# Transformer block pair on one core: the second token half of the output projection six pieces behind the first, latent and first query block in one run with the half eight behind, two more high-part buffers

### What is the reference?

```python
# end of the first block
merged = jax.nn.sigmoid(ga) * (ya @ w_branch_a[i]) + jax.nn.sigmoid(gb) * (yb @ w_branch_b[i])
mix_out = merged @ w_out[i]
ple = jax.nn.sigmoid(x @ w_ple_gate[i]) * (p[i] @ w_ple[i])
x = layer_norm(DEEPNORM_ALPHA * x + mix_out + ple, ln_g[i], ln_b[i])
...
# start of the second block
mod = cond @ w_mod[l] + b_mod[l]
shift_m, scale_m, gate_m, shift_f, scale_f, gate_f = [m[:, None, :] for m in jnp.split(mod, N_MOD, axis=-1)]
h = rms_norm_2(x, g_mix_norm[l]) * (1.0 + scale_m) + shift_m
proj = h @ w_in
q_lat, kv_lat, k_rope, fq, fk, fv, f_logit, gate_a, gate_b = split_cols(proj, IN_SPLIT_SIZES)
```

### Which lines change?

The second half of `wo0 wo1` follows six pieces behind (before: four). `c0` and `fq` become one run whose second half follows eight behind, that is, the first half does all of both blocks and then the second half (before: `c0` alone with four behind, `fq` with none). Two more buffers for high parts, `hl_more`, lie in the place of `att` until block `g0`; until then a piece's high part has eight buffers and not six. The transposes and the row work are hung on other steps: the second half of the merged rows is turned at step 4 of `wo` (before: 1), the first half of `h` at step 12 of `wo` (before: after the run), the second half of `h` at step 6 of the new run (before: step 2 of `c0`). Six matmuls of the identity ahead of `c0` go away.

```diff
--- before.py
+++ after.py
@@ -142,6 +142,7 @@
         pos_att = pos[0]
         att = place("att", [128, 2, 768])
         assert base + pos[0] <= nc.sbuf_usable_end
+        hl_more = place("hl_more", [128, 2, 1024], F32R, at=pos[0])
         pL = place("pL", [128, 2, 2, 256], F32R, at=pos_att)
         p_raw = place("p_raw", [128, 2, 256], at=pos_att + 4096)
         aln = place("aln", [128, 2, 1024], at=L1_at)
@@ -299,7 +300,7 @@
         nloads, npieces = len(loads), len(pieces)
 
 
-        BEHIND = (("bb0 bb1", 4), ("wo0 wo1", 4), ("c0", 4), ("om0 om1", 3), ("wp0 wp1", 4))
+        BEHIND = (("bb0 bb1", 4), ("wo0 wo1", 6), ("c0 fq", 8), ("om0 om1", 3), ("wp0 wp1", 4))
         run_of, steps_of, pe_at, begun, used = {}, {}, {}, {}, {}
         for name in order:
             names, lag = next((r for r in BEHIND if name in r[0].split()), (name, 0))
@@ -324,8 +325,15 @@
         bank_of = {name: 2 * (n % 2) for n, name in enumerate(order)}
         two_before = {name: order[n - 2] if n > 1 else None for n, name in enumerate(order)}
 
+        more_until = blocks["g0"][0]
+        hi_buf = [g % (NH + 2) if g < more_until else (g - npieces + 4) % NH for g in range(npieces)]
+        hi_before = [max((q for q in range(g) if hi_buf[q] == hi_buf[g]), default=None) for g in range(npieces)]
+        last_more = max(g for g in range(more_until) if hi_buf[g] >= NH)
+
         def hi_of(g):
-            return hl[:, (g - npieces + 4) % NH, 0:2 * pieces[g][2]].rearrange("p (k n) -> p k n", k=2)
+            b = hi_buf[g]
+            v = hl[:, b, :] if b < NH else hl_more[:, b - NH, :]
+            return v[:, 0:2 * pieces[g][2]].rearrange("p (k n) -> p k n", k=2)
 
 
         def ring_pair(i):
@@ -523,9 +531,9 @@
                 aux_tokens("mT", 0, "v")
             if name == "wo1":
                 aux_tokens("mT", 1, "v")
+                aux_tokens("hT", 0, "v")
                 aux(("mod", 9), "v")
-                aux_tokens("hT", 0, "v")
-            if name == "c0":
+            if name == "fq":
                 aux_tokens("hT", 1, "a")
             if name == "om1":
                 aux_tokens("mT2", 0, "v")
@@ -635,7 +643,7 @@
         ready_with, at_piece = [], 0
         for t, halves in (step for v in steps_of.values() for step in v):
             first = at_piece
-            while at_piece < npieces and (at_piece < NH or used[at_piece - NH] < t) and all(
+            while at_piece < npieces and (hi_before[at_piece] is None or used[hi_before[at_piece]] < t) and all(
                     freed_by(q) <= t for q in range(pieces[at_piece][0] - NS + 1)):
                 at_piece += 1
             assert all(g < at_piece for g, m in halves), t
@@ -787,6 +795,7 @@
 
             def load_early(q):
                 if q == "shared":
+                    w.wait_ge(pe_w, both(last_more))
                     e.dma_start(w_shared, D["w_route_2"]).then_inc(shared_in, 16)
                 else:
                     load_expert(q)
@@ -1140,14 +1149,9 @@
                 spread_tokens("hT", m, lambda m, j: R[:, m, 128 * j:128 * j + 128], DIAG, lambda m, j0: w.wait_ge(xn_set, m + 1))
 
             project("bb0", L0, l_ready("ybT"), {9: lambda: merged_turn(0)})
-            project("wo0", L1, l_ready("mT"), {1: lambda: merged_turn(1)})
+            project("wo0", L1, l_ready("mT"), {4: lambda: merged_turn(1), 12: lambda: h_turn(0)})
             mod_sum(9)
-            h_turn(0)
-            w.wait_ge(*evacuated(two_before["c0"], 0))
-            for n in range(6):
-                mm(PS[bank_of["c0"]][:, 0:128], ident[:, :], ident[:, :], True, True)
-            project("c0", L0, h_ready, {2: lambda: h_turn(1)})
-            project("fq", L0, h_ready)
+            project("c0", L0, h_ready, {6: lambda: h_turn(1)})
             project("fk", L0, h_ready)
             for m in range(2):
                 b = take(("lT", m))
@@ -1539,8 +1543,8 @@
                             w.wait_ge(xt_in[g], 16)
                             act(L0[:, 0, 2 * g:2 * g + 2, :], XTF[:, 2 * g:2 * g + 2, :], ACT.Copy).then_inc(x_hi, 1)
                         w.wait_ge(*((halves_in[i], 16) if g in (0, 2) else (slot_sem[i % NS], slot_at[i])))
-                        if g >= NH:
-                            w.wait_ge(pe_w, both(g - NH))
+                        if hi_before[g] is not None:
+                            w.wait_ge(pe_w, both(hi_before[g]))
                         act(hi_of(g), view, ACT.Copy).then_inc(hi, 1)
                         if g > 3:
                             side.step(STEPS)
@@ -1658,36 +1662,39 @@
                 square(0, 0)
                 square(0, 1)
 
-            def roots():
-                square_root(0)
-                ln_square(1)
-
-            project("wo0", at={2: first_rows, 7: lambda: ln_square(0), 8: first_squares, 9: roots})
+            project("wo0", at={5: first_rows, 7: lambda: ln_square(0), 8: first_squares, 9: lambda: square_root(0)})
             h_round(0, 0)
-            square(1, 0)
+            ln_square(1)
             h_round(0, 4)
-            square(1, 1)
-            square_root(1)
-            h_round(1, 0)
-            h_round(1, 4)
-            project("c0", lambda m: PR[:, m, :])
+
+            def second_rows():
+                square(1, 0)
+                square(1, 1)
+                square_root(1)
+
+            def second_h():
+                h_round(1, 0)
+                h_round(1, 4)
+
+            project("c0", at={3: second_rows, 6: second_h, 12: lambda: keep("c0", lambda m: PR[:, m, :], ACT.Copy)})
+
+            def fox(name, buf):
+                if name != "fq":
+                    project(name)
+                done(name, 1)
+                act(heads(buf, 1, 66)[:, :, 0:64], PS[bank_of[name] + 1][:, :].rearrange("p (h d) -> p h d", d=64),
+                    ACT.Copy).then_inc(ev_a.sem, 1)
+
+            fox("fq", FQ)
             for base_ in (64, 136):
                 w.wait_ge(lat_v, 1 + (base_ == 136))
                 act(st[:, base_ + 4:base_ + 6], st[:, base_ + 4:base_ + 6], ACT.Sqrt).then_inc(lat_a, 1)
-
-            def fox(name, buf):
-                project(name)
-                done(name, 1)
-                act(heads(buf, 1, 66)[:, :, 0:64], PS[bank_of[name] + 1][:, :].rearrange("p (h d) -> p h d", d=64),
-                    ACT.Copy).then_inc(ev_a.sem, 1)
-
             w.wait_ge(fz_v, 1)
             act(FT, FZ, ACT.Abs).then_inc(own_a, 1)
             w.wait_ge(own_a, 1)
             act(FT, FT, ACT.Exp, scale=-1.0).then_inc(own_a, 1)
             w.wait_ge(own_a, 2)
             act(FT, FT, ACT.Ln, bias=1.0).then_inc(fz_a, 1)
-            fox("fq", FQ)
             fox("fk", FK)
 
             def middle():
@@ -2368,43 +2375,53 @@
                 wo(1, 0)
                 less_mean(0)
                 variance(0)
-                wo(0, 1)
                 scale(0)
                 scaled(0, 0)
                 scaled(0, 1)
 
-            def second_rows():
+            def first_root():
                 w.wait_ge(sq_a, 2)
                 mean_square(0, rt_v)
-                wo(1, 1)
+                wo(0, 1)
                 diagonal(0)
-                mod_sum(9)
-                less_mean(1)
-                variance(1)
-                h_shift(0)
-                scale(1)
-                scaled(1, 0)
-                h_low(0, 0)
-                h_shift(4)
-                scaled(1, 1)
-                h_low(0, 4)
-
-            def third_rows():
+
+            project("wo0", at={3: lambda: wo(0, 0), 5: lambda: completed("mT", tokens=(1,)), 7: first_rows, 9: first_root,
+                               13: lambda: h_shift(0)})
+            wo(1, 1)
+            less_mean(1)
+            h_low(0, 0)
+            variance(1)
+            h_shift(4)
+            scale(1)
+            scaled(1, 0)
+            h_low(0, 4)
+            scaled(1, 1)
+            mod_sum(9)
+
+            def second_root():
                 w.wait_ge(sq_a, 4)
                 mean_square(1, rt_v)
                 diagonal(1)
 
-            project("wo0", at={2: lambda: completed("mT", tokens=(1,)), 3: lambda: wo(0, 0), 7: first_rows, 8: second_rows,
-                               9: third_rows})
-            h_low(1, 0)
-            h_low(1, 4)
+            def second_h():
+                h_low(1, 0)
+                h_low(1, 4)
 
             def pr_evac(m, b):
                 if m == 0:
                     done("c0", 0)
                     e.tensor_copy(PR[:, 0, :], b[:, 0:424]).then_inc(ev_v.sem, 1)
 
-            project("c0", pr_evac)
+            def fox_evac(name, buf):
+                def evac(m, b):
+                    if m == 0:
+                        done(name, 0)
+                        e.tensor_copy(heads(buf, 0, 66)[:, :, 0:64], b.rearrange("p (h d) -> p h d", d=64))\
+                         .then_inc(ev_v.sem, 1)
+                return evac
+
```

(11 more changed lines are left out.)

### What did one profiled run look like?

How to read it: one execution, slowest core, us unless ns; L and a number is a source line. 1 busy time by engine, 2 the same in 40 slices (tenths; PEclk the granted TensorE clock), 3 DMA queues, 4 the chain that set the end, 5 groups by cost and what they waited for, 6 DMA issues and landing times.

```text
span 1017.0 us, 14499 instructions
## 1 busy us (share of the span) xinstructions
PE 995.1 (98%) x5866; PEld 707.9 (70%) x5866; DVE 586.9 (58%) x1032; ACT 441.1 (43%) x731; POOL 380.0 (37%) x363
## 2 busy tenths in 40 slices
PE   9999999999999899999999999999999999999997
PEld 7878888888887787888787665655555564655553
DVE  4899768877966796866666333433333332333353
ACT  5645777656434664667344232222322232222213
POOL 2299999995993089698001100000000000000000
PEclk9999999999999999999999999999999999999999
DMA  9767666567675386565589899999999999999994
GB/s 330 310 223 252 231 208 231 209 215 285 232 239 203 140 301 211 203 202 170 196 329 407 351 426 428 423 427 427 426 427 426 426 424 428 425 429 423 427 425 180
DMA packets 36260, 322.31 MB, mean 317 GB/s; under 512 B 4160, under 2 KB 4192, under 8 KB 13664
## 3 DMA queue, kind: packets, MB, share of 16 engines
q1 hardware_dynamic: 28064, 291.94, 71.7%
q0 software_dynamic: 7840, 28.90, 8.7%
q10 hardware_dynamic: 288, 0.52, 0.1%
HBM read 319.25 MB, written 2.10 MB: 316 GB/s over the span
## 4 chain that ended last, share of the span: by engine, by line
PE 86%; DVE 7%; ACT 3%; DMA 2%; issue 1%; SPq 1%; ACTq 0%; DVEq 0%
PE ps L931 77%; PE ps L1312 6%; PE ps L935 4%; DVE rlo L1879 3%; DVE rt L1879 1%; DMA ring<-in_w_in 1%; ACT hl L1435 1%; DMA ring<-in_w_out 1%; DVE bs L1879 1%; ACT ex L1435 0%; DVE L L1879 0%; ACT L L1435 0%; SPq L803 0%; SPq L804 0%; ACT bs L1435 0%
## 5 line engine op out<-in xcount | busy, mean ns | idle before, releaser
L931 PE MATMUL ps<-hl,L 128*128 128x512 f32 (+1 forms) x1216 | 329.9, 393 | 5.1 <-DVE L L1879 4.1
L931 PEld LDWEIGHTS ps<-hl,L 128*128 128x128 f32 x1216 | 225.1, 188 | 54.5 <-issue 7.0
L1879 DVE TENSOR_TENSOR rlo<-ring,hl 128x1024 fp32r<-128x1024 f32 (+1 forms) x154 | 219.6, 1445 | 71.5 <-ACT hl L1435 70.8
L931 PE MATMUL ps<-slots_all,xe 128*64 128x256 f32 x2048 | 228.1, 381 | 0.0
L1435 ACT ACTIVATE hl<-ring 128x1024 fp32r<-128x1024 f32 (+1 forms) x154 | 160.3, 1055 | 115.3 <-PE ps L931 105.9
L931 PEld LDWEIGHTS ps<-slots_all,xe 128*64 128x64 f32 x2048 | 144.2, 137 | 74.6 <-issue 5.0
L931 PE MATMUL ps<-rlo,L 128*128 128x512 f32 (+1 forms) x608 | 187.5, 389 | 1.1 <-DVE rlo L1879 0.9
L859 POOL TENSOR_SCALAR mring<-mring,st 128x512 f32<-128x512 f32 x84 | 167.4, 1993 | 1.6
L931 PEld LDWEIGHTS ps<-rlo,L 128*128 128x128 f32 x608 | 113.8, 188 | 26.5 <-DVE rlo L1879 3.1
L921 POOL CAST two<-ident 64x64 fp32r<-64x64 f32 x104 | 20.5, 239 | 293.2 <-PE ps L931 275.6
L861 POOL TENSOR_TENSOR macc<-macc,mring 128x512 f32<-128x512 f32 x84 | 126.8, 1509 | 7.0
(11 more groups left out here) (248 smaller groups left out, 886.1 us busy)
## 6 DMA issues: line engine op xcount, KB each, us to landing
slots_all<-in_w_exp_gate SPq DMA_DIRECT2D x32, 2048.0 KB, 25.3
slots_all<-in_w_exp_up SPq DMA_DIRECT2D x32, 2048.0 KB, 26.7
slots_all<-in_w_exp_down SPq DMA_DIRECT2D x31, 2048.0 KB, 28.0
ring<-in_w_in SPq DMA_DIRECT2D x48, 1024.0 KB, 4.9
mring<-in_w_mod POOLq DMA_DIRECT2D x48, 512.0 KB, 4.0
ring<-in_w_out SPq DMA_DIRECT2D x8, 1024.0 KB, 7.1
ring<-in_w_ple_gate SPq DMA_DIRECT2D x4, 1024.0 KB, 5.6
ring<-in_w_branch_a SPq DMA_DIRECT2D x4, 1024.0 KB, 5.5
```

Of the source, the lines that this page charges most:

```text
L931: return e.matmul(o, l, r, start=start, stop=stop)
L1879: return e.tensor_tensor(o, a, b, op)
```

### How fast was the old version?

| | before |
|---|---|
| time, median of 3 | 1021.34 us (1021.08 to 1021.52) |
| time of the profiled execution | 1018.69 us |
| its span | 1017.0 us |
| TensorE (PE) matmuls busy | 995.1 us, 98% |
| TensorE weight loads (PEld) busy | 707.9 us, 70% |
| VectorE (DVE) busy | 586.9 us, 58% |
| ScalarE (ACT) busy | 441.1 us, 43% |
| GpSimd (POOL) busy | 380.0 us, 37% |
| granted TensorE clock, mean | 0.998 |

### What was expected?

The prediction took TensorE, 98% busy, as the bound, so only idle time and needless matmuls at the seam could go: 6.2 us removed, about 5.8 us of new waits, 0.4 us faster, 1020.9 us, range 1017.4 to 1023.8.

### What happened to the run time?

Change in run time: +1.4%.

The changed kernel takes 1036.06 us (median of 4, 1035.82 to 1036.36) against 1021.21 us for the kernel before: ratio 1.0145, 95% interval 1.0124 to 1.0166, so slower by some 15 us.

A forecast was written before the change was run, and what follows sets the result against it.

The forecast's parts named there:

- 6.2 us are to be had: At the seam between the two blocks: 1.5 and 3.2 us of idle time and 1.5 us of identity matmuls go.
- The row chain starts some 4.5 us earlier against the end of the run: Output projection: first half's rows leave two half-steps earlier, six piece-halves behind them instead of four, about 1.36 us each.
- About 5.8 us of new waits: Over the seam and later: new waits were to give back about 5.8 of the 6.2 us removed.
- The wait of 1.5 us at the transposes of the merged rows' second half: TensorE idle before the second transposes of the merged rows: 1.5 us, counted among the 6.2 us removed.
- VectorE makes about four more low parts ahead of the shift, and `c0` starts within 1 us of before: Ahead of `c0`: four more low parts, 1.23 us each, 4.9 us; `c0` starts within 1 us of 345.63.
- The latents' statistics may cost 0.5 us: After `c0`: the latent statistics run closer to the end of `fk` and may cost 0.5 us.
- The strongest way to the other side is 2 to 3 us: Extra low parts and late weights hold the row chain longer than removed waits were worth: 2 to 3 us slower, near 1024.

### Why was the prediction wrong?

The prediction was 1020.9 us, range 1017.4 to 1023.8, in effect no change; the kernel took 1036.06 us, 1.0145 of the kernel before.

The main cause: ScalarE and VectorE work through a fixed order, in which the high and the low part of a weight piece stand among the row work (layer norm, shifts, evacuations) as early as a buffer and a slot are free. Two more buffers moved the pieces forward, ahead of row work that TensorE waits for, and there the engines stood until the weights had landed. Around the seam between the two blocks ScalarE waited 16.0 us for weights of the output projection, before 2.5 us. With the two buffers alone in the kernel before, the time rose by 0.82% (1028.32 us); with the same buffers and the old order of preparation it was 0.08% above (1021.91 us, interval -0.07% to +0.24%). For the changed kernel as a whole, moving pieces behind the row work brought it from 1.0145 to 1.0060 of the kernel before (1027.88 us), with no other edit. In its trace the seam (from the transposes of the first block's merged rows to those of `q` and `k`) took 84.8 us, against 102.5 in the changed kernel and 86.2 before: at the seam all of the loss went by order alone.

Point by point:

- "6.2 us are to be had" from idle time and identity matmuls: right as a count. When pieces were held back, the way from the merged rows to `c0` (the latent block, the first of the second block) took 32.6 us instead of 35.6, so 3 us of it were really won there, 1.5 of them the identity matmuls. In the change itself this stretch took 41.0.
- "The row chain starts some 4.5 us earlier against the end of the run": the sum is off. Six pieces behind instead of four are two matmul groups of 1.36 us, 2.7 us, and the traces show just that: 9.5 us of matmuls between the first half's last group and the end of the output projection, before 6.8.
- "About 5.8 us of new waits": the terms named are 1, 0.8 and 0.5 us, together 2.3; the other 3.5 are given no place. In the traces TensorE's idle time at the seam rose by 9.8 us in all, net of the waits that went.
- The wait of 1.5 us at the transposes of the merged rows' second half was counted as gone: it went, and one of 3.1 us came at the first half's transposes. The prediction looked only at the steps that the diff names and missed that the eight buffers act in every earlier run as well: a piece of the output projection's weights now stood ahead of the merged rows in the run before it, held for a DMA. This step failed outright: a wait that the prediction put at nothing.
- "VectorE makes about four more low parts ahead of the shift, and `c0` starts within 1 us of before": the mechanism was there, and the order also; the size was off. VectorE made six low parts between the first half's evacuation and the shift, before one, TensorE waited 4.2 us ahead of `c0`, before 2.1, and `c0` began 7.2 us later than before, of which 1.8 came from further ahead and 3.1 from the wait just named.
- "The latents' statistics may cost 0.5 us": the term that was mis-sized most. (They are worked out from `c0`'s product and must be done when `fk` ends.) The stretches from `c0` to the turned latents and on to the turned `q` and `k` grew by 6.4 and 4.5 us. The statistics came behind three pieces of `fv` whose weights landed late: ScalarE waited 3.9 us for the first two of them, and TensorE 5.1 us for the statistics. They also had less to hide under: the latents' second half was done 16.6 us before the end of `fk`, before 21.8. With the merged run undone, and the order of the change, the kernel took 1030.24 us, that is 0.46% of the kernel before less.
- The clock had no term. TensorE's granted clock fell from 2.4 to 1.2 GHz around each long wait, for about 20 us in all, and its busy time at the seam rose by 6.5 us although 1.5 us of identity matmuls were gone. But not all of that is a loss of its own: with identity matmuls in the three waits the clock stayed at full for all but some 4 us, and the kernel still took 1033.61 us, since what ended TensorE's waits was the row work. The Trainium skill (TensorE: Matmul & The Clock Gate, section "HAM oscillation — how this bites in real kernels") counts half of the time at the slow clock as the penalty, which would be an estimate of 10 us here. The busy time of this trace comes near it (8.0 us more at the seam for the same matmuls, some of the slow time being idle), the elapsed time does not: with the clock kept 4.4 us came back at the seam, and the whole kernel stood at 1.0141 of the kernel before instead of 1.0145. The measurement decides.
- "The strongest way to the other side is 2 to 3 us": it named the right mechanism, extra low parts and late weights that hold the row chain, but at one place. It acted at three, one behind the other, and the waits added up.

What stays open: the 0.6% that are left with the pieces held back and all else as in the change. In that trace 8.5 of the 8.9 us lie behind the seam, around a wait of 6.5 us for the attention's work, which stood behind low parts of a later block's pieces that this same edit had held back to there. So order is the likely rest, but no run without such a wait was made. What the longer lags are worth in a good order is not priced either: the seam of 84.8 us is 1.4 us shorter than before, and 1.5 us of identity matmuls are gone from it, so they won about nothing there.

### What carries over to other kernels?

When a queue is filled by a rule ("as soon as a buffer is free"), another buffer changes the order of everything in it; list the order before and after, and look for a load that has just been asked for ahead of work that the bottleneck engine waits for. More buffers are free to take if the order is kept: here 0.08% instead of 0.82%. A wait that is mended by moving one item shows up again at the next thing behind the moved items, so judge by the time and not by the wait that went.

### What did the runs show of the hardware?

Matmuls whose moving operand lies in the two new buffers took a little longer than those in the six old ones, in the changed kernel between 105 and 248 us (after the bar: busy us, mean ns of one, idle time before):

```profile
L940 PE MATMUL ps<-hl,L 128*128 128x512 f32 x265 | 72.1, 393 | 0.0
...
L940 PE MATMUL ps<-hl_more,L 128*128 128x512 f32 x80 | 22.2, 400 | 0.0
```

The stretch from the first transposes to the mod sum at 250 us, with TensorE never idle, is 0.9 us longer in it (184.6 us against 183.7). The same 184.6 us came in the kernel with the two more buffers, the lags of before and the old order of preparation. Why is not tested.

Behind a wait of the same length, at the same place in TensorE's order, the clock fell in one execution and not in another. In the attention TensorE waits 1.1 us for `att`. In the kernel before, the twelve matmuls behind it took 1.50 us, and the clock stayed at 2.4 GHz:

```profile
423.23 0.51 PE L931 MATMUL ps<-mnegr,identr 128*128 128x256 f32 x2 [1.13 <-DVE att L2086]
423.57 1.50 PE L931 MATMUL ps<-bs 66*128 66x128 f32 x12
```

In the kernel with the two more buffers and the old order the same twelve took 2.58 us, and the granted clock was 0.61, 0.50 and 0.75 in the three slices of 3 us from 425 us on:

```profile
425.13 0.50 PE L946 MATMUL ps<-mnegr,identr 128*128 128x256 f32 x2 [1.12 <-DVE att L2101]
425.47 2.58 PE L946 MATMUL ps<-bs 66*128 66x128 f32 x12
```

From the transposes of `q` and `k` to the end it took 624.0 us, against 620.7, with 3.3 us more of busy time. What decides it is not tested.
